# Scale as columns with the weights stationary, and four small transfers ahead of four token blocks

### Which function is being tuned?

```python
def ada_modulation(c, w_ada, b_ada):
    mod = jax.nn.silu(c) @ w_ada + b_ada
    shift, scale, gate = jnp.split(mod, 3, axis=-1)
...
    h = xp * (1.0 + scale[:, None, :]) + shift[:, None, :]
    qn, qr, ckv, kr, g_mla, gq, gk, gv, la, g_gla = project(h, cos_p, sin_p, ...)
    mla_o = mla_prompt(qn, qr, ckv, kr, w_uk[l], w_uv[l])
    gla_o, s_fin = gla_chunked(gq, gk, gv, la)
    xp = finish(xp, mla_o, gla_o, g_mla, g_gla, gla_norm_g[l], w_out[l], gate, ln_g[l], ln_b[l])
```

### Which lines change?

The scale is computed with the scale weights as the stationary operand and the two modulation columns (prompt and sample) as the moving one, so that it comes out as columns; the copy and the fold go, and each part has 16 calls of a matmul where it had 8 and 8 (for the fold). Parts 1 to 3 are computed after the fourth piece of the part ahead, not after the third. For piece 0, TensorE waits for each operand just ahead of the matmul that reads it, and not for all of them ahead of the first; ACT and DVE halve the tokens of piece 0 between the two weight slices of part 0. The transfer of `cst` is issued one part later. The four small transfers are issued ahead of the token blocks 1, 3, 4 and 0; the wait for `hO_ready` moves with these.

```diff
@@ -246,7 +246,7 @@
         x_hi, x_lo = cut(RA_parts, 4096, 4, D), cut(RX_parts, 0, T, D)
         kd_hi, kd_lo = (cut(RB_parts, GK * T * j, T, GK) for j in range(2))
         zA = cut(ZA, 0, T, ZW)
-        rows_sc, rows_sh, zsb_a = cut(ZA, 0, D), cut(ZA, D, D), cut(ZA, 2 * D, ZW)
+        rows_sh, zsb_a = cut(ZA, D, D), cut(ZA, 2 * D, ZW)
 
         shW = cut(RG, 0, ZW)
         la_r = [cut(RG, 432 + GK * j, GK) for j in range(2)]
@@ -417,11 +417,12 @@
             load_w_a(0)
             for j in range(2):
                 load_x(768 * j, 768, f"x_in0{j}")
-            load(cst[:], a["cst"], "cst_in")
             for part in range(1, 4):
                 load_scale(part)
                 load_w_a(part)
                 load_x(1536 * part, 1536, f"w_a_x_in{part}")
+                if part == 1:
+                    load(cst[:], a["cst"], "cst_in")
             load_x(D * 6, D, "x_in6")
             load(w_gu[:], a["w_gu"], "w_gu_in")
             load(pt[:], a["pt"], "pt_in")
@@ -435,16 +436,22 @@
             sp.wait_ge(S("shift_rows"), 1)
             load(w_c[0], a["w_c0"], "w_c_in0")
             load(w_c[1], a["w_c1"], "w_c_in1")
-            for i, parts in ((2, 12), (5, 24), (6, 28), (7, 32), (0, 32), (1, 32), (3, 32), (4, 32)):
+            def load_tokens(i, parts):
                 sp.wait_ge(S("U_lo"), parts)
-                if i in (0, 1, 3, 4):
-                    sp.wait_ge(S("hO_ready"), 1)
                 load(x_tok[:, i, :], a["x_tok"][:, i, :], "x_tok_in")
+
+            load_tokens(2, 12)
+            load_tokens(5, 24)
+            load_tokens(6, 28)
+            load_tokens(7, 32)
             sp.wait_ge(S("z_parts"), len(BLOCK_PARTS))
             load(g_q, a["q_norm_g"].to_broadcast([P, QR]), "late_in")
             load(g_gla, a["gla_norm_g"].to_broadcast([P, GW]), "late_in")
             load(state, a["state"], "late_in")
             load(turned[0:32], a["turned"][0:32, :].rearrange("p (a m) -> p a m", a=2), "late_in")
+            sp.wait_ge(S("hO_ready"), 1)
+            for i in (1, 3, 4, 0):
+                load_tokens(i, 32)
             load(w_uq, a["w_uq"], "w_uq_in")
             load(w_c[2], a["w_c2"], "w_c_in2")
             load(keymask, a["keymask"], "keymask_in")
@@ -526,14 +533,18 @@
                 if i >= 6 and part == 0:
                     pe.wait_ge(S("z_plain"), i - 5)
                 out = banks[:, z_bank(i), 0:ZW]
-                pe.wait_ge(S("U_lo"), u + 1)
+                pe.wait_ge(S("U_lo") if u else S("U_hi"), u + 1)
                 for k2 in range(2):
                     k = 2 * part + k2
                     if i == 0:
-                        pe.wait_ge(S("w_lo_ready"), k + 1)
+                        pe.wait_ge(S("w_hi_ready"), k + 1)
                     hi, lo = hT_hi[:, u % 8, k2, :], hT_lo[:, u % 8, k2, :]
                     mm(out, hi, w_hi[k], start=(k == 0), stop=False)
+                    if i == 0:
+                        pe.wait_ge(S("w_lo_ready"), k + 1)
                     mm(out, hi, w_lo[k], start=False, stop=False)
+                    if u == 0:
+                        pe.wait_ge(S("U_lo"), 1)
                     last = mm(out, lo, w_hi[k], start=False, stop=(k == KT - 1))
                 last.then_inc(S("z_parts"), 1)
 
@@ -584,24 +595,18 @@
             pe.wait_ge(S("cs_ready"), 1)
             def scale_part(part):
 
-                rows_of(6 + part % 2, cs, w_scale[part], 256, lambda k: f"scale_in0{k // 4}" if part == 0 else f"scale_in{part}").then_inc(
-                    S("scale_rows"), 1)
-
-            def scale_fold(part):
-
-                pe.wait_ge(S("pack_in"), 16)
-                pe.wait_ge(S("rows_sc"), part + 1)
-                by_columns(lambda j, c, n: banks[32 * j:32 * j + 32, 6 + part % 2, 480 + n * c:480 + n * c + n],
-                           rows_sc[:, 256 * part:256 * part + 256], 2, fold).then_inc(S("scale_folded"), 1)
+                for k in range(KT):
+                    pe.wait_ge(S(f"scale_in0{k // 4}" if part == 0 else f"scale_in{part}"), 16)
+                    for c in range(2):
+                        last = mm(banks[:, 6 + part % 2, 480 + 2 * c:482 + 2 * c], w_scale[part][:, k, P * c:P * c + P], cs[:, k, 0:2],
+                                  start=(k == 0 and c == 0), stop=(k == KT - 1 and c == 1), running=True)
+                last.then_inc(S("scale_columns"), 1)
 
             scale_part(0)
-            scale_fold(0)
             for u in range(24):
                 z_part(u)
-                if u < 18 and u % 6 == 2:
+                if u < 18 and u % 6 == 3:
                     scale_part(u // 6 + 1)
-                if u < 18 and u % 6 == 3:
-                    scale_fold(u // 6 + 1)
             z_part(24)
             z_part(25)
             z_part(26)
@@ -1273,29 +1278,23 @@
                     act.wait_ge(S("z_parts"), u - 7)
                 f(hT_hi[:, u % 8], x_part(i, part), ACT.Copy).then_inc(S("U_hi"), 1)
 
-            def scale_copied(part):
-                act.wait_ge(S("scale_rows"), part + 1)
-                f(rows_sc[:, 256 * part:256 * part + 256], banks[:, 6 + part % 2, 0:256], ACT.Copy).then_inc(S("rows_sc"), 1)
-
-            def weights_hi(part):
-                act.wait_ge(S("sc_ready"), part + 1)
-                w_a_arrived(act, part)
-                for k in range(2 * part, 2 * part + 2):
-                    f(w_hi[k], w_a[:, k, :], ACT.Copy, scale=sc[:, k, 0:1]).then_inc(S("w_hi_ready"), 1)
+            def weights_hi_of(k):
+                act.wait_ge(S("sc_ready"), k // 2 + 1)
+                w_a_arrived(act, k // 2)
+                f(w_hi[k], w_a[:, k, :], ACT.Copy, scale=sc[:, k, 0:1]).then_inc(S("w_hi_ready"), 1)
 
             def plain_out(i):
                 act.wait_ge(S("z_parts"), parts_done(i))
                 f(zA[:, i, :], banks[:, z_bank(i), 0:ZW], ACT.Copy).then_inc(S("z_plain"), 1)
 
-            scale_copied(0)
             for part in range(4):
-                weights_hi(part)
+                weights_hi_of(2 * part)
                 if part == 0:
                     turned_hi(0)
+                weights_hi_of(2 * part + 1)
                 for i in range(1, 6):
                     turned_hi(6 * part + i)
                 if part < 3:
-                    scale_copied(part + 1)
                     turned_hi(6 * part + 6)
             turned_hi(24)
             turned_hi(25)
@@ -1583,19 +1582,18 @@
                 v.tensor_tensor(hT_lo[:, u % 8], x_part(i, part), hT_hi[:, u % 8], ALU.subtract).then_inc(S("U_lo"), 1)
 
             def scale_out(part):
-                dve.wait_ge(S("scale_folded"), part + 1)
+                dve.wait_ge(S("scale_columns"), part + 1)
                 dve.wait_ge(S("pack_in"), 16)
                 ks = slice(2 * part, 2 * part + 2)
                 v.scalar_tensor_tensor(out=sc[:, ks], in0=banks[:, 6 + part % 2, 480:484].rearrange("p (k c) -> p k c", k=2), scalar=1.0,
                                        in1=by_slice(1)[:, ks], op0=ALU.add, op1=ALU.add).then_inc(S("sc_ready"), 1)
 
-            def weights_lo(part):
-                w_a_arrived(dve, part)
-                dve.wait_ge(S("sc_ready"), part + 1)
-                for k in range(2 * part, 2 * part + 2):
-                    dve.wait_ge(S("w_hi_ready"), k + 1)
-                    v.scalar_tensor_tensor(out=w_lo[k], in0=w_a[:, k, :], scalar=sc[:, k, 0:1], in1=w_hi[k], op0=ALU.mult,
-                                           op1=ALU.subtract).then_inc(S("w_lo_ready"), 1)
+            def weights_lo_of(k):
+                w_a_arrived(dve, k // 2)
+                dve.wait_ge(S("sc_ready"), k // 2 + 1)
+                dve.wait_ge(S("w_hi_ready"), k + 1)
+                v.scalar_tensor_tensor(out=w_lo[k], in0=w_a[:, k, :], scalar=sc[:, k, 0:1], in1=w_hi[k], op0=ALU.mult,
+                                       op1=ALU.subtract).then_inc(S("w_lo_ready"), 1)
 
             def columns_out(i):
 
@@ -1641,9 +1639,10 @@
 
             for part in range(4):
                 scale_out(part)
-                weights_lo(part)
+                weights_lo_of(2 * part)
                 if part == 0:
                     turned_lo(0)
+                weights_lo_of(2 * part + 1)
                 for i in range(1, 7):
                     turned_lo(6 * part + i)
             for u in range(25, 30):
```

### What does the profiler show before the change?

The page is one execution under the profiler, slowest core; times in us unless marked ns, Lnnn a source line. Parts: engine busy times, 40 slices in busy tenths (PEclk is TensorE's granted clock), DMA queues, the critical chain, the costliest instruction groups (busy, mean ns, idle before and its releaser), DMA issues.

```text
span 255.9 us, 4884 instructions; the slowest of 8 cores (249.6 to 255.9 us)
## 1 busy us (share of the span) xinstructions
PE 229.0 (89%) x1921; PEld 162.7 (64%) x1921; DVE 116.4 (46%) x281; ACT 102.2 (40%) x250; POOL 48.7 (19%) x104
## 2 busy tenths in 40 slices
PE   0479999999999948899999989999999999999980
PEld 0177789956644423547878974867784887855650
DVE  0043246121945706184066536646581745631175
ACT  4235237123678513383251024646882444300010
POOL 2000000006676634332380410002000000000000
PEclk9999999999999995899999999999999999999995
DMA  6999999949999997000008199096222993000002
GB/s 105 313 300 327 311 343 325 316 181 269 274 271 319 268 309 304 20 1 3 0 0 330 22 386 332 3 223 46 103 75 56 351 309 120 4 0 0 3 0 83
DMA packets 9430, 44.82 MB, mean 175 GB/s; under 512 B 1760, under 2 KB 2752, under 8 KB 7232
## 3 DMA queue, kind: packets, MB, share of 16 engines
q1 hardware_dynamic: 8960, 41.89, 53.2%
q0 software_dynamic: 448, 2.62, 2.7%
HBM read 43.64 MB, written 0.87 MB: 174 GB/s over the span
## 4 chain that ended last, share of the span: by engine, by line
PE 73%; DMA 11%; DVE 5%; SPq 5%; POOL 2%; ACT 2%; issue 2%; DVEq 0%; POOLq 0%; ACTq 0%
PE banks L493 60%; PE banks L946 9%; DMA s_RW<-turned 8%; PE banks L496 5%; SPq L403 5%; DMA s_RA<-w_scale 3%; POOL s_hO L1172 1%; ACT s_RH_parts L1258 1%; POOL s_hO L1174 1%; DVE s_RA L1980 1%; DVE s_small L1982 1%; DVE s_RA L1978 1%; DVE s_RA L1994 0%; DVE s_RH_parts L1857 0%; DVE s_RA L1999 0%
## 5 line engine op out<-in xcount | busy, mean ns | idle before, releaser
L493 PE MATMUL banks<-s_RA_parts,s_RH_parts 128*128 128x432 f32 x192 | 42.9, 378 | 2.7 <-DVE s_RH_parts L1583 2.7
L493 PEld LDWEIGHTS banks<-s_RA_parts,s_RH_parts 128*128 128x128 f32 x192 | 36.9, 197 | 7.3 <-DVE s_RH_parts L1583 2.8
L1583 DVE TENSOR_TENSOR s_RH_parts<-s_RX,s_RH_parts 128x256 fp32r<-128x256 f32 x32 | 11.6, 421 | 22.5 <-ACT s_RH_parts L1258 22.5
L946 PE MATMUL banks<-s_RB_parts,s_RA_parts 128*128 128x256 f32 x112 | 21.8, 293 | 0.0
L946 PEld LDWEIGHTS banks<-s_RB_parts,s_RA_parts 128*128 128x128 f32 x112 | 17.3, 190 | 1.4 <-DVE s_RX_parts L1722 0.8
L493 PE MATMUL banks<-s_RB,s_hO 128*128 128x512 f32 x32 | 18.1, 683 | 0.0
L946 PE MATMUL banks<-s_RB_parts,s_RX_parts 128*128 128x256 f32 x56 | 15.8, 282 | 0.0
L493 PE MATMUL banks<-s_RB,s_qt_mix 128*128 128x256 f32 (+1 forms) x48 | 14.9, 458 | 0.0
L493 PE MATMUL banks<-s_RH,s_hO 128*128 128x512 f32 x32 | 14.6, 599 | 0.0
L1258 ACT ACTIVATE s_ZA<-banks 128x256 f32<-128x256 f32 (+2 forms) x8 | 3.7, 466 | 27.1 <-PE banks L493 27.0
L1258 ACT ACTIVATE s_RG<-banks 128x512 f32<-128x512 f32 (+2 forms) x20 | 8.9, 459 | 12.9 <-PE banks L493 7.2
(11 more groups left out here) (278 smaller groups left out, 430.9 us busy)
## 6 DMA issues: line engine op xcount, KB each, us to landing
s_RB<-w_shift SPq DMA_DIRECT2D x4, 1024.0 KB, 24.4
s_RB<-w_c SPq DMA_DIRECT2D x2, 2048.0 KB, 14.4
s_RX<-x_tok SPq DMA_DIRECT2D x8, 512.0 KB, 20.5
s_RH<-w_c SPq DMA_DIRECT2D x2, 2048.0 KB, 16.1
s_RB<-w_gatec SPq DMA_DIRECT2D x2, 2048.0 KB, 12.7
s_RB<-w_out SPq DMA_DIRECT2D x2, 2048.0 KB, 13.8
s_RA<-w_scale SPq DMA_DIRECT2D x3, 1024.0 KB, 17.3
s_RX<-x_T SPq DMA_DIRECT2D x3, 768.0 KB, 20.6
```

The costliest lines, as they stand in the source:

```text
L493: return nc.tensor.matmul(out, lhsT, rhs, start=start, stop=stop, skip_group_check=running)
L946: last = nc.tensor.matmul(out, v, w, start=(first and n == 0), stop=(i == T - 1 and k % 2 == 1 and n == 2), skip_group_check=True)
L1583: v.tensor_tensor(hT_lo[:, u % 8], x_part(i, part), hT_hi[:, u % 8], ALU.subtract).then_inc(S("U_lo"), 1)
```

### How long did it take before?

| | before |
|---|---|
| median of 3 runs | 256.88 us (255.68 to 276.24) |
| profiled execution, its own time | 257.48 us |
| its span on the slowest core (core 4) | 255.9 us |
| spans of the 8 cores | 249.6 to 255.9 us |
| mean granted TensorE clock of the cores | 0.976 (core 4) to 0.995 (core 1) |
| TensorE (PE) busy | 229.0 us, 89% |
| VectorE (DVE), ScalarE (ACT), GpSimd (POOL) busy | 116.4, 102.2, 48.7 us |
| chain that ended last | PE 73%, DMA 11%, DVE 5%, SyncE's queue 5% |

### What was expected?

TensorE bounds the first stretch; in the second the slowest core waits for small transfers, then runs at a low clock. 256.9 - 7.9 + 0.3 = 249.3 us, stated as 249.8 for a possible wait; range 247.2 to 253.3.

### Faster or slower?

New time over old: 1.044, so slower.

| | before | after |
|---|---|---|
| ratio after / before | 1 | 1.044, 95% interval 1.036 to 1.052: slower |
| executions in the ratio | 255.62, 255.68, 256.88 us | 266.96, 267.66 us |
| profiled execution, its own time | 257.48 us | 267.66 us |
| its span on the slowest core | 255.9 us (core 4) | 265.7 us (core 5) |
| spans of the 8 cores | 249.6 to 255.9 us | 258.8 to 265.7 us |

Some executions, of the kernel before too, had the cores of one die at a lower clock or ended over 1.5% behind the fastest; they are left out of all ratios, and where few are left the text gives them one by one.

The account below looks back on a forecast made before the run.

Parts of the forecast that it names:

- 32 instructions that load 128 columns: 2.2 us.: Scale, each later part: 2.2 us for the new loads against 1.07 + 0.40 us before, 0.8 more, 2.4 in all.
- At the start 2.1 us sooner.: Before the first piece: the copy's 0.59 us, the fold's 0.40 and about 1.1 of 2.69 us idle go.
- A clock of 1.00 in the first stage: First stretch, about 14 to 59 us: TensorE taken as the bound, with no term for a lowered clock.
- The small transfers land at 89 us; the stall and the low clock go, 7.9 us.: Second stretch, core 4: small transfers land at about 89 instead of 95.6 us, saving 4.5 us stall and 3.4 low clock.
- 0.5 us for the wait: Possible wait on the next large weights, landing at about 98 to 101 us, TensorE there at about 100: 249.3 became 249.8.
- The strongest way to the other side: Weight loads 4.4 us a part, +6.6 us, and a 2 us TensorE stall for large weights: about 258 us; slower 0.04.

### Why was the prediction wrong?

It said 249.8 us; the kernel became 4.4% slower. The main cause is the form of the scale. With the weights stationary, TensorE loads 128 columns of float32 weights for every two columns that it moves, 32 times for each of four parts, at 0.109 us each. The column form alone, on the kernel before, made it slower by 4.5%; with rows and fold put back in the changed kernel the ratio is 0.994. On the slowest cores the first stage, up to the shift rows, became 13.4 us longer: 6.75 for three dearer parts, 4.7 for a lowered clock, 2.1 for a later first piece, 0.5 for the four pieces after it, less 0.6 for pieces that nothing divides any more. The second stage won 5.1 us, and 1.6 were lost behind it, which leaves the 9.8 us between the spans.

- **"32 instructions that load 128 columns: 2.2 us."** This is the step that failed. They take 3.49 us at full clock, so a part costs 2.25 us more than before, not 0.8, and three parts 6.75, not 2.4. The estimate doubled a row with 64-column loads (1.12 us for 32, 0.035 each); twice the columns cost 3.1 times as much. It also took 1.47 us for the old rows and fold, which are busy times, one of them from the slow start; from start to start they are 1.24.
- **"At the start 2.1 us sooner."** The first piece began 2.13 us later on the slowest core. The copy and the fold did go, and the idle before the first piece fell from 2.69 to 1.25 us, by 1.4 where 1.1 was forecast. But the first part's scale took 6.96 us of TensorE where rows needed 3.25 (8.26 to 11.51, fold and copy included): its dearer loads were left out of the sum, although it has the same 32, and at the lower clock level of the start each takes 0.218 us, twice 0.109.
- **A clock of 1.00 in the first stage, taken for granted.** The chain of waits showed TensorE without gaps, and the forecast priced only instructions. With two moving columns the clock fell there on every core, 4.7 us on the slowest. With 32 moving columns it stood at 0.97 to 1.00 and the kernel took 4.5 us less; with rows in the changed kernel it stood at 0.97 to 1.00 as well. Cutting the blocks in four gained nothing: falls were no longer recorded, but TensorE stayed at the pace of the lower level until some time between 32 and 37 us.
- **"The small transfers land at 89 us; the stall and the low clock go, 7.9 us."** The mechanism was right, and the second stage did get 7.8 us shorter once nothing else stood in it. But the order of transfers alone gave only 0.5%. Four token blocks (2 MB) moved behind the small transfers still stood ahead of the third large weights, so that no fewer bytes came before them. The forecast put their landing at 98 to 101 us and allowed 0.5 us for the wait. The trace of the kernel before has it at 102.7 us on its slowest core (issued at 78.08, 24.6 us to landing), and TensorE without its 7.9 us would be there at 100.7: a wait of 2.0 us could have been read beforehand. With rows in the changed kernel TensorE of the slowest core waited 2.7 us for them, until 104.8, and its next eight instructions took 5.40 us for 3.60 at a lowered clock. Issuing those weights ahead of the token blocks removed that wait: 250.96 us.
- **"The strongest way to the other side": loads of twice the estimate, and 2 us of stall.** It named the right mechanism, came to 258 us, and a slower kernel got a chance of 0.04. A part took 3.49 us, between the estimate of 2.2 and its 4.4, and the stall was 2.56 us for its 2. It lacked the loads of the first part, which turned 2.1 us sooner into 2.1 later, and the 4.7 us of lowered clock.

The later first stage also delayed the transfers behind it. SyncE holds the first large weights until the shift rows are done, and issued them at 70.24 us on the slowest core where it had issued them at 56.81; from 58 to 66 us the core's DMA engines moved nothing. That is how a wait for the third large weights (2.56 us) stood even in a TensorE that came 13 us later.

### What carries over to other kernels?

Where one operand is one or two columns wide, keep it stationary and move the wide one, in column groups; the Trainium skill says the same in "TensorEngine Tiling (Array Packing)", section "Performance Considerations" (swap the operands and tile by columns when the moving side is narrow), and here the rows, their copy and their fold took 2.25 us less of TensorE a part than the direct columns. Price a small matmul by the columns that it loads, from a row with the same load width and group, the first one too. Before counting a removed wait as gain, look up when the next transfer in the same queue lands on the slowest core (here 102.7 us, in the trace of the kernel before): bytes moved behind one wait may still be ahead of the next.

### What was not expected of the hardware?

- A TensorE that is busy without a gap can lose its clock: with blocks of two-column matmuls among the large ones the granted clock was 0.60 from 50.8 to 58.0 us at 7.20 us busy of 7.20. With rows it happened too, but less: 0.97 was the lowest from 14 to 66 us, against 0.84.
- Nearly 7 us of two-column matmuls back to back at the start (8.13 to 15.09 us) did not raise the pace, and with 32 columns (7.01 us) they did not either; within the four pieces of 432-column matmuls behind them it rose.
- The granted clock reads 1.00 at a kernel's start while each instruction takes twice its later time (0.218 for 0.109 us). In these traces, up to the first recorded fall only the pace of equal instructions tells the level.
